# Up blocks of a two-block transformer kernel: the weights' high part multiplied first in each half chunk, then the low part behind a wait of its own

## The chip, the cores and the metric

One core of a Trainium2 chip runs the whole program. The metric is the device time of one execution in microseconds (us), as the median of several. The profile is of one further execution, read with a hardware profiler. Its engines are TensorE (PE, with its weight loads shown apart as PEld), VectorE (DVE), ScalarE (ACT), GpSimd (POOL) and SyncE (SP), which issues the weight transfers.

## The reference

For one sequence of 256 tokens and a model width of 1024, two blocks run one after the other in float32. The first has two layers: a gated DeltaNet and a blockwise attention, each with a layer norm and followed by a SwiGLU feed-forward. The second block runs a modulated half feed-forward on the sequence and on a context, a bidirectional mLSTM with a Fourier branch, and a last half feed-forward. The change concerns the five feed-forwards, with `D_FF` = `FF_HALF` = 2816:

```python
def swiglu(x, w13, w2):
    g, u = jnp.split(x @ w13, 2, axis=-1)
    return (jax.nn.silu(g) * u) @ w2
```

`x @ w13` is called the up block below, the product with `w2` the down block. They are numbered 0 to 4: 0 and 1 are those of the first block's layers, 2 and 3 the context's and the sequence's first half feed-forward (same weights), 4 the last one.

## The kernel before

Every float32 product is made from operands cut in two: `whi` is the weight rounded to float32r, `wlo` the rest; the activations likewise, in `a_split` (`ah` and `al`, 256 columns each, in one tile). Of the four products of the parts three are computed: high by high, high by low, low by high.

All weights come in 246 chunks of 1 MB (1024 rows by 256 columns for most blocks), in one fixed order, each through a ring of three slots `raw` -> `whi`, `wlo`. SyncE issues a chunk's load once the low part of the chunk three loads earlier is cut (`load_stream`). ScalarE cuts the high part (`cut_hi`, L395, the copy at L400) once the data have landed and TensorE has used the chunk three earlier, and counts `hi_ready`. VectorE cuts the low part (`cut_lo`, L402, the subtraction at L406) once the high part is there, and counts `lo_ready`. Both cuts of chunk c + 3 stand in their engines' streams behind the evacuation of chunk c (`cut_ahead`). Engines run their own streams in order, written out by hand; semaphores tie them together.

In an up block there are 22 chunks. A chunk holds 128 columns of the gate and 128 of the up projection; each of these halves (f = 0, 1) gives one PSUM bank of 512 columns: the left 256 collect high by high and low by high, the right 256 high by low. `up_pe` (L458) waits for `lo_ready` of its chunk and for the banks, then calls `up_products` (L445) for both halves. Per k (eight slices of 128 rows) that is one matmul of 512 columns with `whi` as weights ("high", L452) and one of 256 columns with `wlo` as weights ("low", L455; for the last k L451, ahead of the high one, which closes the accumulation). In up0, up1 and up4 the first chunk is worked in two steps of four k each, as the activations arrive.

Behind a chunk ScalarE copies the right halves out of PSUM (L875, L877), VectorE adds the left halves (L907, L909), ScalarE takes the silu (L881) and cuts the high part of chunk c + 3 (L400), VectorE multiplies (L912), cuts the hidden activations (L901) and then the low part of chunk c + 3 (L406). In some chunks other work stands behind that: in up2 the layer norm of the first block's result (L812, L818, chunks 0 to 3) and the row norm of the sequence (L2326, L2335, L2340, chunk 5). In up2 to up4 TensorE computes a gate row (L2192) behind chunks 9 and 13.

The other dense blocks go through `stream_pe` (L480): the down blocks with 512 columns throughout (L504), the others with 256 (L442) or 512 (L523).

Of the kernel before, what the change touches and what calls it, by code (L numbers as in the profile page):

```python
# [24 lines left out]
T = 256  # L25
TT = T // P
D = 1024
KD = D // P
# [112 lines left out]
def walk(q, body, only=None):  # L141

    for j in range(q.n) if only is None else only:
        body(j, q.cut[j], q.bank[j])
# [8 lines left out]
def build(nc, A, out):  # L153
# [5 lines left out]
    def sb(name, shape, dt=F32):  # L159
        return ctx.enter_context(nc.sbuf_tensor(name, shape, dt))  # L160
# [4 lines left out]
    a_split = sb("a_split", [P, 2, KD, T], F32R)  # L165
    ah, al = a_split[:, 0, :, :], a_split[:, 1, :, :]
# [46 lines left out]
    def S(name, value=None):  # L213

        old, ended = TAKES_OVER.get(name, (name, 0))
        if old not in sems:
            sems[old] = ctx.enter_context(nc.semaphore(old))
        return sems[old] if value is None else (sems[old], value + ended)
# [140 lines left out]
    def bank_free(pe, q, j):  # L359
        if q.last_in[j]:  # L360
            before, i = q.last_in[j]
            pe.wait_ge(*evicted(before.name, i))
# [82 lines left out]
    def up_products(pe, q, j, slot, f, ks):  # L445

        wh, wl = (p[:, slot, :].rearrange("p (k n) -> p k n", k=KD) for p in (whi, wlo))
        o, cols_ = ps[q.bank[j][f]], slice(f * P, f * P + P)
        for k in ks:
            if k == KD - 1:  # L450
                pe.matmul(o[:, 0:T], wl[:, k, cols_], ah[:, k, :], start=False, stop=False)  # L451
            last = pe.matmul(o[:, :].rearrange("p (s t) -> p s t", s=2), wh[:, k, cols_], a_split[:, :, k, :],  # L452
                             start=(k == 0), stop=(k == KD - 1))
            if k < KD - 1:
                pe.matmul(o[:, 0:T], wl[:, k, cols_], ah[:, k, :], start=False, stop=False)  # L455
        return last

    def up_pe(pe, n, more, turn=None):  # L458
        q = segs[f"up{n}"]

        def body(j, c, b):
            pe.wait_ge(*S("lo_ready", c + 1))
            bank_free(pe, q, j)
            if n == 2 and j in (1, 2):
                pe.wait_ge(*S("ln_sum", 12 + (1, 3)[j - 1]))
            if n == 3 and j in (1, 2):
                pe.wait_ge(*S("res_scaled", (1, 3)[j - 1]))
            if turn and j == 0:
                for kh in range(2):
                    pe.wait_ge(*S("act_lo", 4 * turn + kh + 3))  # L470
                    for f in range(2):
                        last = up_products(pe, q, j, c % RING, f, range(4 * kh, 4 * kh + 4))
            else:
                for f in range(2):
                    last = up_products(pe, q, j, c % RING, f, range(KD))
            last.then_inc(S("used"), 1)
            more(j)
        walk(q, body)
# [2815 lines left out]
```

## Time and profile before

| | us |
|---|---|
| median of three runs | 1695.86 |
| lowest and highest of them | 1695.66, 1697.13 |
| the profiled execution | 1696.58 |
| its span, first to last instruction | 1694.8 |
| TensorE busy in the span | 1649.3 |
| VectorE busy | 1037.7 |
| ScalarE busy | 837.9 |

The busy time of an engine is the time in which at least one of its instructions ran. Matmuls overlap, and their ends in the trace are modelled: the time that one takes is read from its start to the next one's start, not from its duration.

### The profile page before, as it was taken

What the parts mean: (1) busy time and instruction counts of PE and PEld (TensorE: products, weight loads), DVE (VectorE), ACT (ScalarE), POOL (GpSimd) and SP (SyncE); (2) the same over time, 40 slices, a digit from 0 to 9 for tenths busy, and PEclk for the clock granted to TensorE, in tenths of its full rate; (3) what the DMA queues carried; (4) which work ended last, traced back from release to release, by engine and by line L of the source; (5) the groups of instructions that cost most, each with busy time, mean ns of one, the idle gap of its engine ahead of it and who ended that gap; (6) DMA issues with size and microseconds to landing.
All of it is one profiled execution on the core that took longest, in us unless ns stands there. A gap on an engine that the chain in (4) does not pass through costs nothing.

```text
span 1694.8 us, 24861 instructions
## 1 busy us (share of the span) xinstructions
PE 1649.3 (97%) x10196; PEld 1416.6 (84%) x10196; DVE 1037.7 (61%) x1339; ACT 837.9 (49%) x1229; POOL 152.2 (9%) x163
## 2 busy tenths in 40 slices
PE   9997999999998999999999999999999999989998
PEld 8995878888776788888888888889889999868886
DVE  5856366664545676657765576658665454666653
ACT  5555435553246355534654465446555354445542
POOL 0232210000001100010001200012000020020000
PEclk9999999999999999999999999999999999999999
DMA  8553397666567777555765666554444142676652
GB/s 257 175 174 106 122 287 206 178 196 198 188 234 257 240 199 199 195 178 157 206 198 174 179 194 183 192 192 152 141 137 148 50 155 93 214 223 184 187 189 88
DMA packets 329160, 306.14 MB, mean 181 GB/s; under 512 B 11953, under 2 KB 286934, under 8 KB 328918
## 3 DMA queue, kind: packets, MB, share of 16 engines
q1 hardware_dynamic: 324390, 296.48, 57.1%
q10 hardware_dynamic: 4384, 7.01, 1.2%
q8 instruction: 81, 1.33, 0.3%
q0 software_dynamic: 272, 1.05, 0.2%
q14 instruction: 33, 0.27, 0.1%
HBM read 303.46 MB, written 1.05 MB: 180 GB/s over the span
## 4 chain that ended last, share of the span: by engine, by line
PE 86%; DVE 5%; ACT 4%; DMA 2%; issue 2%; POOL 1%; SPq 0%; ACTq 0%; DVEq 0%; POOLq 0%
PE ps L452 22%; PE ps L504 18%; PE ps L442 14%; PE ps L455 10%; PE ps L523 8%; ACT whi L400 2%; DMA raw<-in_b_w_qkv 1%; PE ps L451 1%; DVE wlo L406 1%; PE ps L2098 1%; PE ps L2697 1%; PE ps L2596 1%; PE ps L543 1%; PE ps L671 1%; PE ps L678 1%
## 5 line engine op out<-in xcount | busy, mean ns | idle before, releaser
L406 DVE TENSOR_TENSOR wlo<-raw,whi 128x2048 fp32r<-128x2048 f32 x246 | 565.6, 2301 | 372.1 <-ACT whi L400 371.8
L452 PE MATMUL ps<-a_split,whi 128*128 128x512 f32 x1760 | 609.8, 399 | 5.2 <-DVE a_split L735 2.5
L400 ACT CAST whi<-raw 128x2048 fp32r<-128x2048 f32 x246 | 467.4, 1901 | 254.8 <-PE ps L504 154.0
L455 PE MATMUL ps<-a_split,wlo 128*128 128x256 f32 x1540 | 432.0, 281 | 0.0
L452 PEld LDWEIGHTS ps<-a_split,whi 128*128 128x128 f32 x1760 | 317.0, 188 | 69.6 <-issue 6.4
L455 PEld LDWEIGHTS ps<-a_split,wlo 128*128 128x128 f32 x1540 | 290.9, 189 | 10.5 <-issue 1.4
L442 PE MATMUL ps<-a_split,whi 128*128 128x256 f32 x1280 | 234.8, 286 | 0.0
L442 PEld LDWEIGHTS ps<-a_split,whi 128*128 128x128 f32 x1280 | 201.1, 193 | 0.8
L442 PE MATMUL ps<-a_split,wlo 128*128 128x256 f32 x640 | 181.8, 284 | 0.0
L504 PE MATMUL ps<-whi,fh 128*128 128x512 f32 x440 | 171.5, 390 | 0.0
L504 PE MATMUL ps<-whi,fl 128*128 128x512 f32 x440 | 171.2, 389 | 0.0
L504 PE MATMUL ps<-wlo,fh 128*128 128x512 f32 x440 | 171.2, 389 | 0.0
L523 PE MATMUL ps<-whi,a_split 128*128 128x512 f32 x512 | 163.5, 395 | 5.1 <-DVE wlo L406 4.1
L875 ACT COPY f_sig<-ps 128x256 f32<-128x256 f32 x110 | 41.0, 372 | 239.0 <-PE ps L452 227.2
L442 PEld LDWEIGHTS ps<-a_split,wlo 128*128 128x128 f32 x640 | 123.4, 193 | 0.0
L523 PEld LDWEIGHTS ps<-whi,a_split 128*128 128x128 f32 x512 | 96.1, 188 | 27.4 <-DVE wlo L406 5.5
L523 PE MATMUL ps<-wlo,a_split 128*128 128x512 f32 x256 | 99.8, 390 | 0.0
L504 PEld LDWEIGHTS ps<-wlo,fh 128*128 128x128 f32 x440 | 82.6, 188 | 17.2
L504 PEld LDWEIGHTS ps<-whi,fl 128*128 128x128 f32 x440 | 82.6, 188 | 17.1
L504 PEld LDWEIGHTS ps<-whi,fh 128*128 128x128 f32 x440 | 82.6, 188 | 16.8
L907 DVE TENSOR_TENSOR f_sig<-ps,f_sig 128x256 f32<-128x256 f32 x110 | 46.5, 423 | 57.9 <-ACT f_sig L875 57.9
L881 ACT ACTIVATE f_sig<-f_sig 128x256 f32<-128x256 f32 x110 | 46.0, 418 | 46.2 <-DVE f_sig L907 46.2
(400 smaller groups left out, 1833.3 us busy)
## 6 DMA issues: line engine op xcount, KB each, us to landing
raw<-in_f_w SPq DMA_DIRECT2D x132, 512.0 KB, 4.6
raw<-in_w_a SPq DMA_DIRECT2D x132, 512.0 KB, 4.5
raw<-in_w_ada SPq DMA_DIRECT2D x72, 512.0 KB, 4.4
raw<-in_w_in SPq DMA_DIRECT2D x68, 512.0 KB, 4.6
raw<-in_w_b SPq DMA_DIRECT2D x66, 512.0 KB, 4.6
raw<-in_a_w_in SPq DMA_DIRECT2D x32, 512.0 KB, 5.4
raw<-in_b_w_qkv SPq DMA_DIRECT2D x24, 512.0 KB, 6.0
raw<-in_a_w_out SPq DMA_DIRECT2D x8, 512.0 KB, 4.6
```

The source lines that it names most:

```text
L400: act.copy(whi[:, c % RING, :], raw[:, r % RING, :]).then_inc(S("hi_ready"), 1)
L406: dve.tensor_tensor(wlo[:, c % RING, :], raw[:, r % RING, :], whi[:, c % RING, :].bitcast(F32), ALU.subtract).then_inc(S("lo_ready"), 1)
L442: last = pe.matmul(out_ap, a, b, start=(i == 0), stop=(i == n - 1))
L451: pe.matmul(o[:, 0:T], wl[:, k, cols_], ah[:, k, :], start=False, stop=False)
L452: last = pe.matmul(o[:, :].rearrange("p (s t) -> p s t", s=2), wh[:, k, cols_], a_split[:, :, k, :], start=(k == 0), stop=(k == KD - 1))
L455: pe.matmul(o[:, 0:T], wl[:, k, cols_], ah[:, k, :], start=False, stop=False)
L504: last = pe.matmul(ps[4 + 2 * tt + h][:, :], x[:, k, cols_], y[:, kk, n], start=(k == 0 and i == 0), stop=(k == KF - 1 and i == 2))
L523: last = pe.matmul(ps[q.bank[first + tt]][:, :], x[:, 4 * half + kk, cols_], y[:, kk, :], start=(half == 0 and kk == 0 and i == 0), stop=( ...
L543: last = pe.matmul(ps[b][:, f * CC:f * CC + CC], x[:, k, cols_], y[:, k, :], start=(f == 0 and k == 0 and i == 0), stop=(f == 1 and k == 7 ...
L875: act.copy(f_sig[:, j % RING, :], ps[b[0]][:, T:2 * T]).then_inc(S("low_sums"), 1)
L881: act.activation(f_sig[:, j % RING, :], f_sig[:, j % RING, :], ACT.Silu).then_inc(S("silu"), 1)
L907: dve.tensor_tensor(sig, ps[b[0]][:, 0:T], sig, ALU.add).then_inc(S("gate_sum"), 1)
```

## The change

In `up_products` the highs of all k but the last come first, then a wait for `lo_ready`, then the lows of all k, then the last high. `up_pe` waits for `hi_ready` at a chunk's start and no longer for `lo_ready`. The matmuls, their operands and their number are the same.

```diff
         wh, wl = (p[:, slot, :].rearrange("p (k n) -> p k n", k=KD) for p in (whi, wlo))
         o, cols_ = ps[q.bank[j][f]], slice(f * P, f * P + P)
+        def high(k):
+            return pe.matmul(o[:, :].rearrange("p (s t) -> p s t", s=2), wh[:, k, cols_], a_split[:, :, k, :],
+                             start=(k == 0), stop=(k == KD - 1))
         for k in ks:
-            if k == KD - 1:
-                pe.matmul(o[:, 0:T], wl[:, k, cols_], ah[:, k, :], start=False, stop=False)
-            last = pe.matmul(o[:, :].rearrange("p (s t) -> p s t", s=2), wh[:, k, cols_], a_split[:, :, k, :],
-                             start=(k == 0), stop=(k == KD - 1))
             if k < KD - 1:
-                pe.matmul(o[:, 0:T], wl[:, k, cols_], ah[:, k, :], start=False, stop=False)
+                last = high(k)
+        pe.wait_ge(*S("lo_ready", q.cut[j] + 1))
+        for k in ks:
+            last = pe.matmul(o[:, 0:T], wl[:, k, cols_], ah[:, k, :], start=False, stop=False)
+        if KD - 1 in ks:
+            last = high(KD - 1)
         return last
 
     def up_pe(pe, n, more, turn=None):
         q = segs[f"up{n}"]
 
         def body(j, c, b):
-            pe.wait_ge(*S("lo_ready", c + 1))
+            pe.wait_ge(*S("hi_ready", c + 1))
             bank_free(pe, q, j)
```

## Rows read from the trace of the kernel before

**Rows 1.** The page: busy time, share of the span and instructions of each engine.

```profile
PE 1649.3 (97%) x10196; PEld 1416.6 (84%) x10196; DVE 1037.7 (61%) x1339; ACT 837.9 (49%) x1229; POOL 152.2 (9%) x163
```

**Rows 2.** TensorE's instructions by line, whole run: busy us, mean ns | idle before.

```profile
L452 PE MATMUL ps<-a_split,whi 128*128 128x512 f32 x1760 | 609.8, 399 | 5.2 <-DVE a_split L735 2.5 <-DVE wlo L406 1.9 <-DVE xn L2285 0.8
```

**Rows 3.** TensorE's waits, whole run: us in total, times, longest.

```profile
PE ps L452 <- DVE wlo L406: 1.9, 3, 1.3
```

**Rows 4.** Timeline of TensorE in up2: start, length, what, idle before it.

```profile
801.66 0.39 PE L452 MATMUL ps<-a_split,whi 128*128 128x512 f32 x1
802.39 0.50 PE L452 MATMUL ps<-a_split,whi 128*128 128x512 f32 x1 [0.34 <-DVE wlo L406]
802.72 0.28 PE L455 MATMUL ps<-a_split,wlo 128*128 128x256 f32 x1
...
808.62 0.50 PE L452 MATMUL ps<-a_split,whi 128*128 128x512 f32 x1 [0.35 <-DVE wlo L406]
...
819.74 0.39 PE L452 MATMUL ps<-a_split,whi 128*128 128x512 f32 x1
821.39 0.50 PE L452 MATMUL ps<-a_split,whi 128*128 128x512 f32 x1 [1.25 <-DVE wlo L406]
...
827.11 1.02 PE L2192 MATMUL ps<-g_diag,table 128*128 128x512 f32 x2
827.56 0.80 PE L452 MATMUL ps<-a_split,whi 128*128 128x512 f32 x1
```

**Rows 5.** VectorE and ScalarE in up2: timeline of the cuts, ScalarE's waits (768 to 827).

```profile
800.04 2.29 DVE L406 TENSOR_TENSOR wlo<-raw,whi 128x2048 fp32r<-128x2048 f32 x1 [0.97 <-ACT whi L400]
...
806.27 2.29 DVE L406 TENSOR_TENSOR wlo<-raw,whi 128x2048 fp32r<-128x2048 f32 x1 [0.96 <-ACT whi L400]
...
811.19 2.29 DVE L406 TENSOR_TENSOR wlo<-raw,whi 128x2048 fp32r<-128x2048 f32 x1 [0.97 <-ACT whi L400]
...
817.11 1.89 ACT L400 CAST whi<-raw 128x2048 fp32r<-128x2048 f32 x1
...
819.04 2.29 DVE L406 TENSOR_TENSOR wlo<-raw,whi 128x2048 fp32r<-128x2048 f32 x1 [0.97 <-ACT whi L400]
...
823.95 2.29 DVE L406 TENSOR_TENSOR wlo<-raw,whi 128x2048 fp32r<-128x2048 f32 x1 [0.96 <-ACT whi L400]
...
ACT f_sig L881 <- DVE f_sig L907: 25.5, 9, 4.1
ACT f_sig L875 <- PE ps L452: 3.7, 1, 3.7
```

**Rows 6.** Timelines of a steady stretch, up4: VectorE's low cuts, then TensorE.

```profile
1592.40 2.29 DVE L406 TENSOR_TENSOR wlo<-raw,whi 128x2048 fp32r<-128x2048 f32 x1 [0.97 <-ACT whi L400]
...
1598.04 2.29 DVE L406 TENSOR_TENSOR wlo<-raw,whi 128x2048 fp32r<-128x2048 f32 x1 [0.97 <-ACT whi L400]
...
1597.08 0.28 PE L455 MATMUL ps<-a_split,wlo 128*128 128x256 f32 x1
...
1597.31 0.63 PE L452 MATMUL ps<-a_split,whi 128*128 128x512 f32 x2
1597.78 0.28 PE L455 MATMUL ps<-a_split,wlo 128*128 128x256 f32 x1
...
1600.13 0.63 PE L452 MATMUL ps<-a_split,whi 128*128 128x512 f32 x2
1600.60 0.28 PE L455 MATMUL ps<-a_split,wlo 128*128 128x256 f32 x1
```

**Rows 7.** The chain that ended last: start, us, what (runs of equal matmuls).

```profile
46.27 5.86 PE ps L442 x48
...
371.14 59.86 PE ps L504 x264
...
1315.49 5.75 PE ps L442 x48
```

**Rows 8.** One stretch of up2: us, engines' busy time (instructions), granted clock, DMA share, GB/s.

```profile
796.30:827.10 30.80, 28.86 (x161) 24.45 (x161) 23.22 (x33) 17.88 (x31) 3.10 (x4) 1.00 0.70 190
```

## The prediction

> **What bounds the kernel now.** I read the page's busy table first. TensorE is busy 1649.3 of 1694.8 us, 97% [rows 1], so no reordering can win more than some 45 us, and only what is idle in the stage that changes. That stage is the five up blocks (up0 to up4), the only callers of `up_products`. Its line L452 holds the 1760 "high" products of 512 columns [rows 2]: 5 blocks x 22 chunks x 2 halves x 8 slices; by the code as many "low" ones of 256 columns go with them.
>
> Next, the waits of TensorE over the whole run. For the low part of the weights (wlo, L406) an up block's first matmul waited 3 times, 1.9 us in all [rows 3]; the other entries of the line, 2.5 us for the activations (L735) and 0.8 for the residual (L2285), are waits that this change doesn't touch [rows 2]. The three waits all fall into up2, and the matmuls around them show the places [rows 4]: chunks 6, 7 and 9 of up2. The row's idle figure counts from a modelled end of the matmul, so I take starts instead. A high normally takes 0.235 us from its start to the next start (0.46 to 0.47 for the two of an x2 row [rows 6]). 801.66 + 0.235 to 802.39 is 0.50 us late; the stall at 808.62, with the same idle time in its row, is as long; 819.74 + 0.235 to 821.39 is 1.41. A restart also takes 0.33 us to its next matmul (802.39 to 802.72) instead of 0.235, 0.10 more, so 0.3 for the three. Together 2.7 us.
>
> Why there? The cuts of VectorE and ScalarE in the same stretch answer it [rows 5]. Here the loop "sum on VectorE, silu and high cut on ScalarE, low cut on VectorE, then one part of the layer norm or the row norm on VectorE" is longer than a chunk: the low cuts start at 800.04 and 806.27, 6.23 us apart against TensorE's 5.64 [rows 6]. So TensorE's lead is used up. ScalarE waits 25.5 us for L907 in this stretch and for TensorE only once, for 3.7 us [rows 5], so that loop runs by itself and not by TensorE. After 819.04 the extra work is over, and the loop (cuts at 4.91 us) catches up.
>
> In a steady stretch it is otherwise [rows 6]. Cuts start 5.64 us apart, TensorE's own pace. ScalarE and VectorE cut three chunks ahead, and the low cut that ends at 1598.04 + 2.29 = 1600.33 is for chunk 18 of up4, while TensorE is just beginning chunk 17 (the x2 row at 1600.13 holds the last high of 16 and the first of 17). The low part is thus ready 5.6 us before its use. All waits for it in the five blocks are the three of [rows 3].
>
> **The change part by part.**
>
> *The wait at a chunk's start.* It becomes the one for the high part (hi_ready), which comes a low cut (2.29 us) plus 0.03 earlier [rows 5]. The low part is now asked for after seven highs, 7 x 0.235 = 1.64 us into the half. I replay up2 with the cuts where they are, since their loop doesn't wait for TensorE here. Chunk 6 can start at 801.90 (before: 802.39); its low part (800.04 + 2.29 = 802.33) is asked for at 803.54: no wait. It ends at 807.54. Chunk 7: high part there since 806.24 (0.03 ahead of its low cut), low part at 808.56, asked for at 809.18: no wait; it ends at 813.18. Chunk 8: low part at 813.48, asked for at 814.82: no wait; it ends at 818.82. Chunk 9: the high part is there at 817.11 + 1.89 = 819.00, so it starts at about 819.06, 0.24 late; with the restart's 0.10 the seven highs are over at 820.80; the low part still arrives at 821.33 and TensorE goes on at 821.39. From there eight lows, the last high and the second half remain: 0.94 + 0.235 + 2.82 = 4.00, plus 0 to 0.10 for the restart: 825.39 to 825.49, where before it was 827.11. The gain is 1.6 to 1.7 us, I take 1.6. It is what seven highs are worth: the last stall is set by the low cut at 821.33, and everything gained ahead of it is swallowed there, except that seven highs now lie before the wait and not behind it. What is late next: nothing. The cut for chunk 10 ends at 826.24 (4.91 later), and TensorE asks for it after 825.5 + 0.45 for a gate row (827.11 to 827.56 [rows 4]) + 1.64 = 827.6.
>
> *The added waits.* There are 226 calls of `up_products` (220 halves, and the first chunk of up0, up1 and up4 is cut in two), each with one wait for lo_ready, nearly all long fulfilled. Queued behind each is only TensorE's own stream. Price from below: at a chunk's start there are already two waits (lo_ready, the bank), and the two highs on either side take 1600.13 to 1600.60 = 0.47, as do the two between the halves of a chunk with no wait between them, 1597.31 to 1597.78 = 0.47 [rows 6]. So 0.00 us each, at most the 0.01 that the rows resolve: 0 to 2.3 us over 226. From above: a wait that TensorE takes as it takes a stall, with a restart behind it, costs 0.10 us [rows 4]: 22.6 us. I take 0, since the chunk's start is the nearest row: the same engine, the same stream, waits that are fulfilled.
>
> *The order.* 1760 pairs, same matmuls, other neighbours. A pair costs 5.64 / 16 = 0.3525 us. Does a high become cheaper behind a high? The x2 rows have just that, two highs in a row: 0.47 and 0.47, 0.235 each. And a low behind a low: 1597.08 to 1597.31 holds two, 0.23, some 0.1175 each at the rows' resolution of 0.01 [rows 6]. 0.235 + 0.1175 is the 0.3525 of the alternating pair. So 0. The bounds, from rows farther off: long runs of 512 columns in the down blocks go at 59.86 / 264 = 0.2267, runs of 256 columns elsewhere at 5.75 / 48 = 0.1198 to 5.86 / 48 = 0.1221 [rows 7]. If both hold, a pair is 0.3465, 6.0 ns less: -10.6 us. If the highs stay at 0.235 and only the lows take the pace of those runs, 2.3 to 4.6 ns more on the 7 lows of 8 that follow a low (1540): +3.5 to +7.1 us. I take the x2 rows' answer because they are of the same tiles in the same place; both ends stay for the range.
>
> One point speaks against runs of lows: every low brings its own weights, and in a run the load of the next ones has only a low of 256 columns beside it, where now it has a high of 512 every other time. The row for it is L442, a run of 256-column matmuls with 128x128 weights, at 0.1198 to 0.1221 [rows 7], 2.3 to 4.6 ns over a low's 0.1175. The Trainium skill (TensorE: Matmul & The Clock Gate, section LDWEIGHTS) puts a load at columns / 1.2 ns, so 107 ns here, an estimate that fits under a low's 0.1175: by the page the sum has 0 for this, by the L442 row up to +7.1 us.
>
> *The clock.* The granted clock is 1.00 over the stretch with the stalls [rows 8], so filling 2 us of gaps gives nothing back there.
>
> *Sum*, against the profiled execution's 1696.58 us (span 1694.8, 1.8 around it): -1.6 + 0 + 0 = 1694.95. That execution lies 0.72 above the median of 1695.86, so the median goes to 1694.2. Nothing behind up2 swallows it: TensorE is the longest engine to the end, and the later waits (0.8 us for the residual in up3, 2.5 for the activations in up4 [rows 2]) start from TensorE's own products and move with it.
>
> **The rivals.** The measurement tells 0.2%, 3.4 us, from no change: faster is under 1692.5, slower over 1699.3.
>
> (a) The order is worth something: highs in a run take the pace of the down blocks. -1.6 - 10.6: 1683.7. For it: 0.2267 in [rows 7] with the same column count. Against: the x2 rows. It decides from 1.0 ns a pair (1.8 us).
>
> (b) Slower: the wait in mid-stream makes TensorE start anew in each half chunk, even where it is fulfilled, and the matmul behind the first low starts 0.10 us late, as after a stall. 22.6 - 1.6: 1716.9. For it: the 0.33 us behind each restart. Against: no such step at a chunk's start. It decides from 0.022 us a wait (5.0 / 226).
>
> (c) Lows in a run take L442's pace: +3.5 to +7.1 - 1.6: 1697.7 to 1701.3. For it: the same shape and weights in [rows 7]. Against: the two lows in a row of [rows 6].
>
> (d) It does nothing: another wait (the residual, a sum's bank) takes up what up2 gives back: 1695.9. Against: the replay has no other wait in reach.
>
> **How the numbers follow.** Forecast (1692.6 to 1696.5) 0.66, (a) 0.12, (b) 0.06, (c) 0.10, (d) 0.06. Faster: (a), and 0.02 of small gains of order: 0.14. Slower: (b), and 0.03 of (c): 0.09. The rest, 0.77, is within 0.2%. The predicted time is the forecast's, 1694.2. The range runs from 1689, half of (a), to 1699.5, most of (c); outside lie (b), the full (a) and (c)'s end, under 0.2.
>
> **What the profile after would show.** Right: TensorE's wait for wlo in up2 falls from three stalls to one, in chunk 9, of about 0.6 us ahead of a 256-column product, with perhaps a 0.2 us wait for whi ahead of it; up2 shorter by 1.6 us, the other up blocks the same to 0.3 us; half chunks still of 2.82 us. Wrong: half chunks of another length (2.77 for (a), 2.83 to 2.85 for (c), 2.92 for (b)), or a step of 0.33 us between the seventh high and the first low all over the five blocks.

## The result, and the profile after

The changed kernel takes 1688.67 us (median of six runs, 1684.86 to 1694.29); the kernel before, run beside it, 1694.66. The ratio is 0.9962, with a 95% interval of 0.9947 to 0.9977: faster by 0.38%, some 6.4 us, where 1.6 was forecast. 1688.67 lies just under the range given. The profiled execution took 1690.47 us with a span of 1688.6, 6.2 us less than before.

TensorE's row of the page and its two lines of the up blocks (L450 is the high product now, L457 the low one) answer to [rows 1, 2]:

```profile
PE 1645.2 (97%) x10196; PEld 1419.4 (84%) x10196; DVE 1037.0 (61%) x1339; ACT 837.4 (50%) x1229; POOL 152.2 (9%) x163
...
L450 PE MATMUL ps<-a_split,whi 128*128 128x512 f32 x1760 | 447.5, 394 | 4.0 <-DVE a_split L739 2.7 <-DVE xn L2289 0.8 <-ACT whi L400 0.5
L457 PE MATMUL ps<-a_split,wlo 128*128 128x256 f32 x1760 | 246.3, 282 | 0.4 <-DVE wlo L406 0.4
```

The busy times of these two lines can't be set against L452 in [rows 2]: where equal matmuls follow each other, their overlap is counted once, and the neighbours changed. The pace is read from starts, below.

The waits went as foretold: of three on the low cut [rows 3] one is left, and one on the high cut is new. They stand one behind the other in chunk 9 of up2 (timeline of TensorE, then of the two cuts; [rows 4, 5] are the same places before):

```profile
817.29 0.39 PE L450 MATMUL ps<-a_split,whi 128*128 128x512 f32 x1
818.22 1.91 PE L450 MATMUL ps<-a_split,whi 128*128 128x512 f32 x7 [0.54 <-ACT whi L400]
820.55 1.22 PE L457 MATMUL ps<-a_split,wlo 128*128 128x256 f32 x8 [0.42 <-DVE wlo L406]
821.61 2.00 PE L450 MATMUL ps<-a_split,whi 128*128 128x512 f32 x8
```

```profile
816.28 1.89 ACT L400 CAST whi<-raw 128x2048 fp32r<-128x2048 f32 x1
...
818.20 2.29 DVE L406 TENSOR_TENSOR wlo<-raw,whi 128x2048 fp32r<-128x2048 f32 x1 [0.96 <-ACT whi L400]
```

The seven highs start at 818.22, when the high cut is there (816.28 + 1.89 = 818.17), and the lows at 820.55, when the low cut is (820.49).

What was not foretold stands in the steady stretches, where nothing waits. Cuts of VectorE and then TensorE itself in up4, against [rows 6]:

```profile
1592.24 2.29 DVE L406 TENSOR_TENSOR wlo<-raw,whi 128x2048 fp32r<-128x2048 f32 x1 [0.97 <-ACT whi L400]
...
1597.83 2.29 DVE L406 TENSOR_TENSOR wlo<-raw,whi 128x2048 fp32r<-128x2048 f32 x1 [0.97 <-ACT whi L400]
```

```profile
1591.49 2.00 PE L450 MATMUL ps<-a_split,whi 128*128 128x512 f32 x8
1593.33 1.12 PE L457 MATMUL ps<-a_split,wlo 128*128 128x256 f32 x8
1594.28 2.00 PE L450 MATMUL ps<-a_split,whi 128*128 128x512 f32 x8
```

A chunk takes 5.59 us, no longer 5.64. Eight highs in a row (the last of one half and seven of the next) take 1593.33 - 1591.49 = 1.84, 0.230 each against 0.235; eight lows 0.95, 0.119 each against 0.1175. A half is 2.79 and a pair 0.3492 us: 3.3 ns less, 1760 times, 5.9 us. The granted clock is 1.00 over each of the five blocks, before and after, so the clock is not the reason.

### The profile page after: what moved, and what is told of

It is laid out like the page before. It is cut to its first block and busy times, and to the rows that moved or that the text cites. A ratio compares the mean times of both kernels' runs of the same rounds, so it can differ in the third digit from the quotient of the medians.

```text
span 1688.6 us, 24861 instructions
## 1 busy us (share of the span) xinstructions
PE 1645.2 (97%) x10196; PEld 1419.4 (84%) x10196; DVE 1037.0 (61%) x1339; ACT 837.4 (50%) x1229; POOL 152.2 (9%) x163
## 5 line engine op out<-in xcount | busy, mean ns | idle before, releaser
L450 PE MATMUL ps<-a_split,whi 128*128 128x512 f32 x1760 | 447.5, 394 | 4.0 <-DVE a_split L739 2.7
L450 PEld LDWEIGHTS ps<-a_split,whi 128*128 128x128 f32 x1760 | 316.6, 189 | 64.8 <-issue 8.4
L457 PEld LDWEIGHTS ps<-a_split,wlo 128*128 128x128 f32 x1760 | 240.7, 190 | 18.6 <-DVE wlo L406 0.9
L457 PE MATMUL ps<-a_split,wlo 128*128 128x256 f32 x1760 | 246.3, 282 | 0.4 <-DVE wlo L406 0.4
L442 PE MATMUL ps<-a_split,whi 128*128 128x256 f32 x1280 | 234.8, 286 | 0.0
L442 PEld LDWEIGHTS ps<-a_split,whi 128*128 128x128 f32 x1280 | 201.1, 193 | 0.8
L442 PE MATMUL ps<-a_split,wlo 128*128 128x256 f32 x640 | 181.7, 284 | 0.0
L442 PEld LDWEIGHTS ps<-a_split,wlo 128*128 128x128 f32 x640 | 123.4, 193 | 0.0
```

Source lines behind the costliest of these rows:

```text
L442: last = pe.matmul(out_ap, a, b, start=(i == 0), stop=(i == n - 1))
L450: return pe.matmul(o[:, :].rearrange("p (s t) -> p s t", s=2), wh[:, k, cols_], a_split[:, :, k, :], start=(k == 0), stop=(k == KD - 1))
L457: last = pe.matmul(o[:, 0:T], wl[:, k, cols_], ah[:, k, :], start=False, stop=False)
```

## The experiments

Since TensorE sets the pace in a steady stretch, the time of a chunk is read from the starts of VectorE's low cuts there, over several chunks of up0; the five blocks of one profile agree in it to 0.01 us. Of each kernel the first and the last cut of such a stretch are shown. Before, nine chunks take 351.74 - 300.98 = 50.76, 5.640 each; after the change 353.05 - 302.77 = 50.28, 5.587:

```profile
300.98 2.29 DVE L406 TENSOR_TENSOR wlo<-raw,whi 128x2048 fp32r<-128x2048 f32 x1 [0.97 <-ACT whi L400]
...
351.74 2.29 DVE L406 TENSOR_TENSOR wlo<-raw,whi 128x2048 fp32r<-128x2048 f32 x1 [0.97 <-ACT whi L400]
```

```profile
302.77 2.29 DVE L406 TENSOR_TENSOR wlo<-raw,whi 128x2048 fp32r<-128x2048 f32 x1 [0.97 <-ACT whi L400]
...
353.05 2.29 DVE L406 TENSOR_TENSOR wlo<-raw,whi 128x2048 fp32r<-128x2048 f32 x1 [0.97 <-ACT whi L400]
```

**The new order alone.** The changed kernel, with the low part waited for at the chunk's start:

```diff
-        pe.wait_ge(*S("lo_ready", q.cut[j] + 1))
         for k in ks:
             last = pe.matmul(o[:, 0:T], wl[:, k, cols_], ah[:, k, :], start=False, stop=False)
...
-            pe.wait_ge(*S("hi_ready", c + 1))
+            pe.wait_ge(*S("lo_ready", c + 1))
```

> The new order of the products, but the low part is waited for at the chunk's start as before. Theory O (order: a high behind lows takes 0.235 us and only the third and later ones of a run take 0.227 to 0.230): a chunk of the up blocks takes 5.59 us as after the change, the three stalls of up2 on the low cut stay (2.5 to 3.5 us in all, since TensorE comes sooner), so 4.5 to 5.5 us faster than before. Theory W (the wait moved behind the highs gives all of it): 5.64 us a chunk, no change.

Measured: 0.9964 of the time before (0.9952 to 0.9976), and 308.15 to 347.25 for seven chunks, 5.586:

```profile
308.15 2.29 DVE L406 TENSOR_TENSOR wlo<-raw,whi 128x2048 fp32r<-128x2048 f32 x1 [0.91 <-ACT whi L400]
...
347.25 2.29 DVE L406 TENSOR_TENSOR wlo<-raw,whi 128x2048 fp32r<-128x2048 f32 x1 [0.97 <-ACT whi L400]
```

So the order gives nearly all of it. What the wait adds is seen in up2 alone: the first and the last of ScalarE's copies of a chunk's sums there, in the kernel before, with the new order alone, and after the whole change:

```profile
773.93 0.37 ACT L875 COPY f_sig<-ps 128x256 f32<-128x256 f32 x1 [3.67 <-PE ps L452]
...
896.64 0.37 ACT L875 COPY f_sig<-ps 128x256 f32<-128x256 f32 x1 [2.56 <-PE ps L452]
```

```profile
772.22 0.37 ACT L878 COPY f_sig<-ps 128x256 f32<-128x256 f32 x1 [3.60 <-PE ps L450]
...
894.41 0.37 ACT L878 COPY f_sig<-ps 128x256 f32<-128x256 f32 x1 [2.50 <-PE ps L450]
```

```profile
773.04 0.37 ACT L879 COPY f_sig<-ps 128x256 f32<-128x256 f32 x1 [3.60 <-PE ps L450]
...
893.58 0.37 ACT L879 COPY f_sig<-ps 128x256 f32<-128x256 f32 x1 [2.51 <-PE ps L450]
```

122.71, 122.19 and 120.54 us. The wait is worth 122.19 - 120.54 = 1.65 us, beside the order. The order gives 0.52 in this block, where it gives 0.95 to 1.12 in each of the other four: about half of it is swallowed by the stalls, which the faster TensorE only reaches sooner.

**The wait alone.** The old order, the high part waited for at the start, the low part behind the first high:

```diff
         for k in ks:
             if k < KD - 1:
                 last = high(k)
+            if k == ks[0]:
+                pe.wait_ge(*S("lo_ready", q.cut[j] + 1))
             last = low(k)
```

> The old alternating order, with the high part waited for at the chunk's start and the low part ahead of the first low, behind one high. Theory O: 5.64 us a chunk, the last stall of up2 shorter by one high, 0.2 us faster at most. Theory W: the chunk takes 5.59 us and the kernel is 5 to 6 us faster.

Measured: 1.0004 (0.9995 to 1.0013) and 5.640 us a chunk; up2 is 0.29 us shorter, a little more than the one high that was expected. The 226 waits in mid-stream cost nothing that shows.

```profile
308.90 2.29 DVE L406 TENSOR_TENSOR wlo<-raw,whi 128x2048 fp32r<-128x2048 f32 x1 [0.92 <-ACT whi L400]
...
348.38 2.29 DVE L406 TENSOR_TENSOR wlo<-raw,whi 128x2048 fp32r<-128x2048 f32 x1 [0.97 <-ACT whi L400]
```

**Runs of two, of four and of sixteen.** In the first two the low part is waited for at the chunk's start:

```diff
+        for g in range(ks[0], ks[-1] + 1, 2):      # 4 in the other kernel
+            for k in range(g, g + 2):
+                if k < KD - 1:
+                    last = high(k)
+            for k in range(g, g + 2):
+                last = low(k)
```

> Order only, wait at the chunk's start as before: two highs, two lows, two highs and so on. Theory O: no high is the third of a run, so 5.63 to 5.64 us a chunk, no change. Rival T (each change between 512 and 256 columns costs a fixed time, 3.3 ns a pair saved by having almost none of them): half of the changes are gone, so 5.61 us a chunk, 2.5 to 3 us faster.

> Order only, wait at the chunk's start: four highs, four lows, three highs, four lows, one high. So far a half chunk took 2.820 us in the alternating order, 2.813 in runs of two, 2.793 in runs of eight, against 2.772 for eight highs at the 0.2267 of the down blocks and eight lows at 0.1198. Theory D (the highs behind a run of lows are slow, and only from the third or so do they come down): 2.800 to 2.806 us a half, 5.60 to 5.61 a chunk, 3 to 4 us faster. Rival T (a fixed time per change from lows to highs, 7 changes in the alternating order, 4, 2 and 1 in the others, 4.5 ns each by the two ends): 2.797 us a half, 5.595 a chunk.

In the third, the highs of both halves come first, then the wait, the lows of both, and the two last highs:

```diff
+        for f in range(2):
+            for k in ks:
+                if k < KD - 1:
+                    last = high(f, k)
+        pe.wait_ge(*S("lo_ready", q.cut[j] + 1))
+        for f in range(2):
+            for k in ks:
+                last = pe.matmul(ps[q.bank[j][f]][:, 0:T], wl[:, k, f * P:f * P + P], ah[:, k, :], start=False, stop=False)
+        if KD - 1 in ks:
+            for f in range(2):
+                last = high(f, KD - 1)
```

> The new order drawn over the whole chunk: the highs of both halves, then the wait for the low part, then the lows of both halves, then the two last highs. Theory D: one run of 16 highs behind 16 lows per chunk in place of two of eight; the extra of 21 ns per run is there once: 5.565 us a chunk against 5.587, 2.4 us faster than the changed kernel in 110 chunks. The low part is asked for after 14 highs, 3.2 us into the chunk, so that the last stall on it in up2 goes, and that on the high part stays: 0.5 us more. In all 8 to 10 us faster than before. Rival: long runs of 256 columns drain TensorE's lead and the rest of a run is no cheaper: 5.587, as the changed kernel.

Runs of two: 0.9993 (0.9985 to 1.0002), 39.38 / 7 = 5.626. Runs of four: 0.9972 (0.9962 to 0.9983), 33.56 / 6 = 5.593. Runs of sixteen: 0.9947 (0.9929 to 0.9964), 33.40 / 6 = 5.567.

```profile
308.58 2.29 DVE L406 TENSOR_TENSOR wlo<-raw,whi 128x2048 fp32r<-128x2048 f32 x1 [0.92 <-ACT whi L400]
...
347.96 2.29 DVE L406 TENSOR_TENSOR wlo<-raw,whi 128x2048 fp32r<-128x2048 f32 x1 [0.97 <-ACT whi L400]
```

```profile
313.16 2.29 DVE L406 TENSOR_TENSOR wlo<-raw,whi 128x2048 fp32r<-128x2048 f32 x1 [0.97 <-ACT whi L400]
...
346.72 2.29 DVE L406 TENSOR_TENSOR wlo<-raw,whi 128x2048 fp32r<-128x2048 f32 x1 [0.97 <-ACT whi L400]
```

```profile
312.58 2.29 DVE L406 TENSOR_TENSOR wlo<-raw,whi 128x2048 fp32r<-128x2048 f32 x1 [0.97 <-ACT whi L400]
...
345.98 2.29 DVE L406 TENSOR_TENSOR wlo<-raw,whi 128x2048 fp32r<-128x2048 f32 x1 [0.97 <-ACT whi L400]
```

Against 16 pairs at the pure paces of [rows 7], 16 x 0.3465 = 5.544 us:

| runs of | runs of lows in a chunk | chunk, us | over 5.544, ns | per run of lows, ns |
|---|---|---|---|---|
| one (before) | 14 | 5.640 | 96 | 7 |
| two | 8 | 5.626 | 82 | 10 |
| four | 4 | 5.593 | 49 | 12 |
| eight (after) | 2 | 5.587 | 43 | 21 |
| sixteen | 1 | 5.567 | 23 | 23 |

Neither the fixed price per change nor "only the third high and later ones come down" fits all rows: four came out better than the second said (5.60 to 5.61), and two worse than the first said (5.61). What holds is that the extra of a run of lows grows far less than its length. The starts of the single matmuls show why (up0, 300 to 345 us, means). After the change the highs behind a run of lows take 0.233, 0.236, 0.228, 0.233 and 0.231 us to the next start, and from the sixth on 0.227, the down blocks' pace; the lows take 0.113, 0.119 and then 0.120. In runs of sixteen it is the same, with 0.227 from the sixth high to the sixteenth. So a run of highs costs some 27 ns more in its first five, a run of lows some 4 to 6 less, and what follows in the run adds nothing: 21 and 23 ns in the last two rows. Why it is the first five stays open.

Among the orders that compute the same, the version with runs of sixteen is the fastest here (5.565 was expected for it). Its five blocks, from the first copy to the last, take 590.56 us together, 2.40 less than the changed kernel's 592.96; between the two ratios the intervals don't decide.

**The highs' reading in one piece.** The old order, with the two activation parts of one k side by side:

```diff
-    a_split = sb("a_split", [P, 2, KD, T], F32R)
+    a_split = sb("a_split", [P, KD, 2, T], F32R)
...
-            last = pe.matmul(o[:, :].rearrange("p (s t) -> p s t", s=2), wh[:, k, cols_], a_split[:, :, k, :],
+            last = pe.matmul(o[:, :], wh[:, k, cols_], a_split[:, k, :, :].rearrange("p s t -> p (s t)"),
```

> The old order and waits, but the high and low activations of one k lie side by side, so that a high reads its 512 columns in one piece and no longer in two of 256 lying 8 KB apart. Theory O: 5.64 us a chunk, no change. Rival P (the highs pay for the two pieces, 0.235 us against 0.2267 in the down blocks): a pair takes 0.3465 us, a chunk 5.54, 10 us faster.

Measured: 0.9997 (0.9987 to 1.0006), 39.48 / 7 = 5.640. The two pieces cost nothing.

```profile
308.58 2.29 DVE L406 TENSOR_TENSOR wlo<-raw,whi 128x2048 fp32r<-128x2048 f32 x1 [0.92 <-ACT whi L400]
...
348.06 2.29 DVE L406 TENSOR_TENSOR wlo<-raw,whi 128x2048 fp32r<-128x2048 f32 x1 [0.97 <-ACT whi L400]
```

**Lows with the high tile's weights, and lows of 512 columns.** Two single executions; the old order, the low product changed in both of its places:

```diff
-                pe.matmul(o[:, 0:T], wl[:, k, cols_], ah[:, k, :], start=False, stop=False)
+                pe.matmul(o[:, 0:T], wh[:, k, cols_], ah[:, k, :], start=False, stop=False)
```

> The old alternating order, but the 256-column products take their weights from the high tile (the part low by high is replaced by high by high a second time). Theory D (what counts is the narrow matmul between the wide ones): 5.64 us a chunk as before. Rival S (weight loads that come from two tiles in turn): 5.55 to 5.59 us a chunk, as in the new order or better. The low cut is still made and waited for.

```diff
-                pe.matmul(o[:, 0:T], wl[:, k, cols_], ah[:, k, :], start=False, stop=False)
+                pe.matmul(o[:, :].rearrange("p (s t) -> p s t", s=2), wl[:, k, cols_], a_split[:, :, k, :], start=False, stop=False)
```

> The old alternating order, but every low product is taken over both activation parts, 512 columns (the part low by low is computed too). Theory D: without narrow matmuls all take the 0.2267 of the down blocks, 32 a chunk: 7.25 us. Rival: alternating between the two weight tiles or reading in two pieces costs by itself: 0.2345 each, 7.50 us a chunk.

Measured: 1700.08 us and 39.47 / 7 = 5.639 a chunk for the first (the kernel before beside it 1694.33 to 1701.69), so it isn't the two tiles. The second took 1872.07 us and 36.27 / 5 = 7.254 a chunk, 0.2267 for each of 32 matmuls: with both tiles in turn and the reading in two pieces, but nothing narrow, all go at the down blocks' pace. It takes narrow matmuls between the wide ones for the pair to become dearer.

```profile
308.75 2.29 DVE L406 TENSOR_TENSOR wlo<-raw,whi 128x2048 fp32r<-128x2048 f32 x1 [0.92 <-ACT whi L400]
...
348.22 2.29 DVE L406 TENSOR_TENSOR wlo<-raw,whi 128x2048 fp32r<-128x2048 f32 x1 [0.97 <-ACT whi L400]
```

```profile
309.63 2.29 DVE L406 TENSOR_TENSOR wlo<-raw,whi 128x2048 fp32r<-128x2048 f32 x1 [0.97 <-ACT whi L400]
...
345.90 2.29 DVE L406 TENSOR_TENSOR wlo<-raw,whi 128x2048 fp32r<-128x2048 f32 x1 [0.97 <-ACT whi L400]
```

**Half of the weight columns.** Three single executions: the old order with lows of 64 weight columns, the old order with six of eight highs so, and the new order with such lows. The diff is the first one's; the second does the same to `wh` for k = 1 to 6, the third to the lows of the changed kernel.

```diff
-                pe.matmul(o[:, 0:T], wl[:, k, cols_], ah[:, k, :], start=False, stop=False)
+                pe.matmul(o[0:64, 0:T], wl[:, k, f * P:f * P + 64], ah[:, k, :], start=False, stop=False)
```

> The old alternating order, but each low product takes only 64 of its 128 weight columns (half of the low part's output rows are left out). In this order a low's weights are loaded beside a high of 512 columns and a high's beside a low of 256. Theory L (the load of the next high's 128 columns doesn't quite fit beside a low, and the high behind it pays): the loads beside the lows are the same, so 5.62 to 5.64 us a chunk. Rival M (what costs is that matmul widths change, whatever the loads): 5.64 as well; it is the other kernel that tells the two apart. Rival N (the load of a low's weights beside a high disturbs the high's reading): a pair at 0.3465 or less, 5.54 a chunk or less.

> The old alternating order, but the six middle highs of each half take only 64 of their 128 weight columns (half of their output rows are left out). Theory L: six of the seven loads beside a low are half as long, so the extra of 6 to 7 ns goes from 12 pairs of a chunk, and some of the lows' own 0.1178 with it: 5.45 to 5.56 us a chunk. Rival M (the change of widths): 5.64.

> The changed kernel, each low product with 64 of its 128 weight columns as in the run before (half of the low part's output rows are left out). Theory Q (the extra of the alternating order comes of the weight loads: with the lows' loads halved it is already gone at 5.527 us a chunk): the new order has nothing left to win beside that, 5.50 to 5.53 us a chunk, but for the shorter pace of a run of lows itself (0.110 to 0.114 against 0.1198). Rival M (the change of widths, whatever the loads): the new order wins its 0.053 here too, 5.47.

Measured over eight chunks: 44.22 / 8 = 5.528, 44.16 / 8 = 5.520 and 44.05 / 8 = 5.506 us a chunk (1684.19, 1684.34 and 1684.00 us; the kernel before beside them 1698.26, 1698.26 and 1697.61).

```profile
302.14 2.29 DVE L406 TENSOR_TENSOR wlo<-raw,whi 128x2048 fp32r<-128x2048 f32 x1 [0.97 <-ACT whi L400]
...
346.36 2.29 DVE L406 TENSOR_TENSOR wlo<-raw,whi 128x2048 fp32r<-128x2048 f32 x1 [0.97 <-ACT whi L400]
```

```profile
302.20 2.29 DVE L406 TENSOR_TENSOR wlo<-raw,whi 128x2048 fp32r<-128x2048 f32 x1 [0.97 <-ACT whi L400]
...
346.36 2.29 DVE L406 TENSOR_TENSOR wlo<-raw,whi 128x2048 fp32r<-128x2048 f32 x1 [0.97 <-ACT whi L400]
```

```profile
301.82 2.29 DVE L406 TENSOR_TENSOR wlo<-raw,whi 128x2048 fp32r<-128x2048 f32 x1 [0.97 <-ACT whi L400]
...
345.87 2.29 DVE L406 TENSOR_TENSOR wlo<-raw,whi 128x2048 fp32r<-128x2048 f32 x1 [0.97 <-ACT whi L400]
```

Two things go with the weight columns: the load (0.19 us from start to end in the trace's weight-load rows, 0.13 with 64 columns) and the output rows of the product. No version here separates them.

The third version shows a saving that theory L and rival M left out. TensorE in up0:

```profile
331.31 2.00 PE L450 MATMUL ps<-a_split,whi 128*128 128x512 f32 x8
333.15 1.08 PE L457 MATMUL ps<-a_split,wlo 128*64 128x256 f32 x8
334.07 2.00 PE L450 MATMUL ps<-a_split,whi 128*128 128x512 f32 x8
```

Eight highs take 1.84 us as with whole lows, but eight lows 0.92 and not 0.95: from the third low of a run on they take 0.113 each, where whole ones take 0.120. Sixteen lows at 0.113 take about 0.107 us less than sixteen at 0.120, and the first version saved 0.112 a chunk, hardly more. So that version decides neither for nor against theory L (5.62 to 5.64) or rival M (5.64). The second, 5.520, lies within theory L's range, but the pace of a run of halved highs was not measured.

Set against pure paces of its own, 16 x (0.2267 + 0.1133) = 5.440, the alternating order with halved lows is 88 ns a chunk dearer, nearly the 96 with whole ones. The new order is 66 dearer, where it was 43. So the price of alternating has not gone, as theory Q had it, though its range for the time holds; and the new order wins 0.022 us a chunk where it won 0.053, so rival M's 5.47 is out too. That the order's gain comes from the weight loads is not shown. By which step inside TensorE a narrow matmul between wide ones makes the pair dearer stays open.

## Why the prediction was wrong

**The order: the step that failed.** I put it at 0, and by the pace it is -5.9 us: -3.3 ns a pair over 1760 pairs, between the 0 that I took and the -6.0 ns of the lower bound. Some 5 us of it reach the end, as up2's stalls swallow about half of that block's share. The x2 rows of [rows 6] had two highs behind each other at 0.235, and I let them stand for eight. For two they were right: the kernel with runs of two wins only 0.014 us a chunk. A run of eight is another thing. In the profile after, the first two highs behind the lows take 0.233 and 0.236, the third to the fifth 0.228 to 0.233, and the sixth to the eighth 0.227. The pace is not a matter of the neighbour alone but of what lies up to five matmuls back, and the sample of two ended before it falls. The bound from the long runs of [rows 7] was from rows farther off in place and nearer in length; it held the truth better than the rows of the same tiles. The half chunk of 2.79 us is the sign of being wrong that was named, between 2.82 and the 2.77 of rival (a).

The opening sentence had a gap as well: it let a reordering win only what is idle in the stage that changes. In up0, up1 and up4 TensorE is busy from the first copy to the last, before and after, and yet each of these blocks became 1.01 to 1.12 us shorter. A busy TensorE can become faster where its matmuls come at another pace.

**Rival (a)** had the right mechanism, with a chance of 0.12, and was sized at the full pace of the down blocks, which a run reaches only with its sixth high; a little over half of it came.

**The wait at the chunk's start** was right. 1.6 to 1.7 us were forecast, and beside the new order alone it is 1.65, all in up2. The two stalls of chunk 9 came as described: the low part about 0.6 us late (818.22 + 0.10 + 7 x 0.235 = 819.96, to 820.55), the high part 0.70 late (817.29 + 0.23 to 818.22) and not 0.24. That difference is the order's gain of the chunks ahead, 0.05 each: the loop of the cuts doesn't follow TensorE there, as [rows 5] showed, and so gives it no more.

**The added waits** were right at 0: 5.640 us a chunk with them and the old order. Rival (b), at 22.6 us, is excluded by that.

**Rival (c)**, the lows in a run at L442's pace: they do take it, 0.119 each in the run of eight. It is some 1.5 ns a low, 2.6 us over 1760, and the highs' 5 ns outweigh it. The Trainium skill (TensorE: Matmul & The Clock Gate, section LDWEIGHTS) puts a load at columns / 1.2 ns, an estimate of 107 ns that fits under a low and gives 0 here. The runs differ: within a run the lows take 0.120 us with 128 weight columns and 0.113 with 64, so something that goes with the columns, the load or the output rows, does show beside a low, and the measurement decides.

**The sum.** From the first to the last copy the five blocks are 6.36 us shorter: the order 4.19 in four of them and 0.52 in up2, the wait 1.65. The five first chunks, 0.05 each, lie ahead of that.

## What to carry to other kernels

Where a narrow matmul stands between wide ones that each load their weights, measure the pair against the paces of pure runs before calling the order free; if the pair is dearer, put the wide ones in a long run and the narrow ones in another, and don't read the price of a run of eight from a run of two. A semaphore wait that is long fulfilled cost nothing in the TensorE stream in either place tried here, behind the first high (5.640 us a chunk with and without) and behind the seventh (5.587 with, 5.586 without). Where a loop of other engines sets a stall, what is gained ahead of it is swallowed, except for the work that moves from behind the wait to ahead of it.

## What the runs showed of the hardware

The pair of a 512-column and a 256-column matmul in float32r with 128x128 weights takes 0.3525 us in turn, 0.3479 in runs of sixteen, and 0.3465 by the paces of the pure runs, all at a granted clock of 1.00. Behind a run of narrow matmuls only the first five wide ones are slower than in a pure run, at 0.228 to 0.236 us against 0.227. Halving the weight columns of the 256-column ones alone brings the alternating pair to 0.3455, and a narrow matmul within a run from 0.120 to 0.113.

The five blocks of one profile repeat to 0.01 us a chunk, while the stretch from the last copy of up0 to the first of up1 took 215.0 to 218.8 us over the profiles of these kernels, whatever their change, and that from up3 to up4 420.9 to 424.7. What lies outside the five blocks took 1093.3 to 1099.0 us over these profiles (the one with widened lows apart), so a change of 1 us in the blocks is seen in the profile's blocks and not in a single time of the whole kernel.
